# Seven half products for eight in the z columns of an input projection

## The chip, the cores and the metric

The kernel runs on one core of a Trainium2 chip. The metric is device time of one execution in microseconds (us), as the median of several runs; lower is better.

## What is computed

One layer of a hybrid decoder for 520 tokens (512 of a prompt, 8 samples), all in float32. Only the part around the change is shown; after it come the router, a mixture of 32 experts and a last gated addition.

```python
a = _rmsnorm(h, norm_mix)
proj = a @ w_in                       # columns: v_pool 512, z 512, xbc 768, dt 8
pool_out, new_pool = _pool_mixer(v_pool, pool_buf, pos0, ...)
ssd_out, ... = _ssd_mixer(z, xbc, dt_raw, ...)
    # inside: y = y.reshape(n, L, SSD_WIDTH) * jax.nn.silu(z)
    #         yg = yg * lax.rsqrt(mean(yg * yg) + EPS)    (2 groups)
h = h + jnp.concatenate([pool_out, ssd_out], axis=-1) @ w_out
h = h + _hier_moe(_rmsnorm(h, norm_ffn), ...)
```

## The kernel before

Everything lives in one SBUF tensor `mem` whose regions are reused by stage. Each engine has one instruction list, written by hand; semaphores tie the lists together, so the order of the work is the order of the code in each engine's block.

The normed input stands transposed in `aT`: 8 row blocks `k` of 128 features, each with 520 tokens. The input projection makes tiles of 128 output columns. `inproj(j, k0, k1)` (L671) multiplies the row blocks k0 to k1 of tile j with `aT`, in two halves of 260 tokens (`HALF`), each half into a PSUM bank of its own: 16 products for a whole tile. Tiles 7 to 10 are v, tiles 11 to 14 (`J_Z` on) are z. The calls of `inproj` are cut into pieces and stand between other products on TensorE, so that it has work while the other engines prepare the state space part.

What TensorE does from 92 us on, in order: rest of the last v tile; first half of z tile 0; chunk states S (L792); second half of z0 and first of z1; transposes of the last state (L802) and the output sums Y (L814, L823); rest of z1; pool maps 0 and 1 (L837); z2 and half of z3; pool maps 2 and 3; rest of z3; the output projection's first four row blocks for the first token tile (`outproj_part(0, 0, 4)`, L856); the column sums for the grouped norm (L882); `outproj_part(1, 0, 4)`; then, after `s_mix_ready`, the second half of the rows.

ScalarE takes each finished z tile from PSUM through Silu into `zs` (`out(j)`, L1282 and L1283), scales the pool maps (`pool_scale`, L1360, two operations of 260 for each group), squares the gated y (L1366), and makes the norm's factor (L1380, L1384). VectorE makes `xdtE` and `cdH` (L1833 to L1837), scales `eE` (L1840), runs the chain of states `H` (L1851 to L1855), takes Y (L1858), sums the samples' outputs (`sample_sum(t)`, L1845, after `s_samp_done`), gates y with z (L1867, L1868) and writes the normed mixture (L1872).

GpSimd (POOL) runs one list from 70 us on: `pool_group(g)` (L1576 to L1593: window sums and differences for the four windows; g + 1 passes of L1584) and `sample_state(t)` (L1604 to L1609: the state update of the eight samples), in the order group 0, group 1, state 0, group 2, state 1, group 3, state 2, state 3. Each `sample_state` ends with `s_samp_done`. Later it adds the squares (L1622).

SyncE (SP) issues most transfers in order: the down matrix of expert 3 after `s_BC_eE_done`; the first half of `w_out`; stores; the second half of `w_out` when all z tiles are done (it overwrites `w_z`); and the experts' matrices from `s_mix_ready` on.

## Time and profile before

| | |
|---|---|
| median of 3 runs | 531.56 us (531.06 to 531.88) |
| profiled execution: time | 531.51 us |
| profiled execution: span | 529.7 us |
| TensorE busy | 500.3 us, 94% of the span |
| VectorE busy | 216.4 us, 41% |
| ScalarE busy | 154.7 us, 29% |
| GpSimd busy | 111.3 us, 21% |
| chain that ended last | TensorE 71%, DMA 12%, VectorE 7%, SyncE's queue 7% |

The span runs from the first instruction to the last; the execution's time has 1.8 us more around it. Shares are averages over stages: the change lies between 89 and 137 us, and what is read there is which engine's list is waited for.

### The profile page before, as it was taken

To read this page: it belongs to the slowest core of one execution; us is meant where nothing else is said; L and a number is where in the kernel's file an instruction comes from. 1 tells how busy PE (TensorE), PEld (TensorE's weight loads), DVE (VectorE), ACT (ScalarE), POOL (GpSimd) and SP (SyncE) were. 2 spreads that over 40 slices of the span, in tenths; PEclk is the share of its full clock that TensorE was granted. 3 is DMA by queue.
4 is the path that set the end of the run, shared out by engine and by line. 5 is a ranking of instruction groups with operands and counts; after the bars stand their busy time and mean duration, and the time that the engine had idled before them with its cause. 6 is when DMAs were issued, how large, how long until landed. Compare 5 with 4: busy or idle time off the path is not lost.

```text
span 529.7 us, 7868 instructions
## 1 busy us (share of the span) xinstructions
PE 500.3 (94%) x3130; PEld 304.3 (57%) x3130; DVE 216.4 (41%) x518; ACT 154.7 (29%) x318; POOL 111.3 (21%) x169
## 2 busy tenths in 40 slices
PE   5999999999999999899999999999796989999994
PEld 4888886888645445565555555555353553444443
DVE  2187597623033548762222222222211111568545
ACT  1436263202524113212222222222212124444323
POOL 0300057995201002101111111111101112021001
PEclk9999999999999999999999999999998899999998
DMA  8994000603459996799999999999999997970112
GB/s 307 388 339 129 1 1 1 239 11 69 169 202 398 418 384 236 284 403 412 414 418 414 415 415 413 418 413 418 414 417 416 415 410 282 372 301 4 39 41 80
DMA packets 42729, 149.90 MB, mean 283 GB/s; under 512 B 14748, under 2 KB 15388, under 8 KB 33572
## 3 DMA queue, kind: packets, MB, share of 16 engines
q1 hardware_dynamic: 35040, 135.89, 65.5%
q0 software_dynamic: 5152, 8.71, 4.5%
q10 hardware_dynamic: 2500, 4.79, 2.4%
q8 instruction: 25, 0.41, 0.3%
q14 instruction: 12, 0.10, 0.0%
HBM read 143.33 MB, written 17.33 MB: 303 GB/s over the span
## 4 chain that ended last, share of the span: by engine, by line
PE 71%; DMA 12%; DVE 7%; SPq 7%; ACT 1%; issue 1%; POOLq 0%; ACTq 0%; POOL 0%; DVEq 0%
PE PS L1114 14%; PE PS L1227 10%; PE PS L671 10%; PE PS L856 10%; DMA mem<-in_exp_w_up 9%; PE PS L1135 7%; PE PS L642 6%; PE PS L631 4%; SPq L494 3%; SPq L498 2%; SPq L506 1%; DVE mem L1791 1%; DMA mem<-choice_rows 1%; PE PS L1121 1%; DMA mem<-in_w_a 1%
## 5 line engine op out<-in xcount | busy, mean ns | idle before, releaser
L1114 PE MATMUL PS<-mem 128*64 128x256 f32 x512 | 121.9, 393 | 9.3 <-DMA mem<-in_exp_w_up 9.0
L1115 PE MATMUL PS<-mem 128*64 128x256 f32 x512 | 121.9, 393 | 0.0
L1114 PEld LDWEIGHTS PS<-mem 128*64 128x64 f32 x512 | 69.5, 141 | 45.9 <-DMA mem<-in_exp_w_up 9.1
L671 PE MATMUL PS<-mem 128*128 128x260 f32 x320 | 73.2, 385 | 0.0
L1115 PEld LDWEIGHTS PS<-mem 128*64 128x64 f32 x512 | 69.5, 141 | 0.0
L671 PEld LDWEIGHTS PS<-mem 128*128 128x128 f32 x320 | 59.9, 190 | 10.6 <-issue 1.5
L2106 DVE TENSOR_TENSOR mem<-PS,mem 64x256 f32<-64x256 f32 x32 | 13.7, 428 | 124.0 <-ACT mem L1435 123.8
L1135 PE MATMUL PS<-mem 128*64 128x512 f32 x256 | 62.0, 605 | 1.1 <-ACT mem L1441 0.7
L856 PE MATMUL PS<-mem 128*128 128x512 f32 x128 | 57.5, 599 | 0.0
L1227 PE MATMUL PS<-mem 128*128 128x512 f32 (+1 forms) x144 | 56.0, 546 | 0.0
L1435 ACT ACTIVATE mem<-PS 64x256 f32<-64x256 f32 x32 | 12.1, 377 | 106.3 <-PE PS L1115 106.3
L1227 PEld LDWEIGHTS PS<-mem 128*128 128x128 f32 x144 | 27.0, 190 | 26.6 <-issue 25.8
L631 PEld LDWEIGHTS PS<-mem 128*128 128x128 f32 (+4 forms) x254 | 30.1, 168 | 20.3 <-issue 17.6
L631 PE MATMUL PS<-mem 128*128 128x128 f32 (+4 forms) x254 | 38.7, 282 | 1.3 <-DVE mem L2146 0.8
L1440 ACT ACTIVATE mem<-PS 64x512 f32<-64x512 f32 x32 | 18.9, 591 | 68.1 <-PE PS L1135 66.0
L856 PEld LDWEIGHTS PS<-mem 128*128 128x128 f32 x128 | 23.5, 190 | 25.6 <-issue 25.4
L1645 POOL DMA_INDIRECT choice_rows<-mem,out_all x13 | 13.1, 1011 | 110.6 <-ACT mem L1441 101.5
L642 PE MATMUL PS<-mem 128*128 128x260 f32 x128 | 31.0, 407 | 5.7 <-DMA mem<-in_w_a 5.7
L1557 POOL TENSOR_TENSOR mem<-mem 128x1 f32<-128x1 f32 (+1 forms) x20 | 4.4, 219 | 144.1 <-ACT mem L1392 55.7
L642 PEld LDWEIGHTS PS<-mem 128*128 128x128 f32 x128 | 25.8, 204 | 10.0 <-DMA mem<-in_w_a 5.6
L1135 PEld LDWEIGHTS PS<-mem 128*64 128x64 f32 x256 | 15.5, 136 | 23.6 <-issue 18.3
L1641 POOL DMA_INDIRECT mem<-u_rows,idx_all x16 | 16.3, 1017 | 57.2 <-PE PS L631 46.1
(296 smaller groups left out, 547.7 us busy)
## 6 DMA issues: line engine op xcount, KB each, us to landing
mem<-in_exp_w_down SPq DMA_DIRECT2D x32, 1024.0 KB, 24.1
mem<-in_exp_w_gate SPq DMA_DIRECT2D x32, 1024.0 KB, 22.6
mem<-in_exp_w_up SPq DMA_DIRECT2D x32, 1024.0 KB, 22.2
mem<-in_w_out SPq DMA_DIRECT2D x2, 2048.0 KB, 7.5
mem<-in_ple_gate_w SPq DMA_DIRECT2D x2, 2048.0 KB, 17.7
mem<-choice_rows SPq DMA_DIRECT2D x4, 1024.0 KB, 14.9
mem<-in_x_prompt SPq DMA_DIRECT2D x4, 512.0 KB, 14.2
mem<-in_w_v SPq DMA_DIRECT2D x1, 2048.0 KB, 24.8
```

What stands on the lines that cost most here:

```text
L494: sp.dma_start(gu[slot][:, 0:KT, :], a["exp_w_gate"][src_e].rearrange("a (p k) f -> p (a k) f", p=P)).then_inc(w_full[slot], 16)
L631: return pe.transpose(dst, src, ident[0:n, 0:n])
L642: ins = pe.matmul(PS[A_BANKS[j][h]][:, 0:HALF], COLS[j][2][:, k, :], xg[k // 4][:, k % 4, h * HALF:(h + 1) * HALF], start=(k == 0), stop=( ...
L671: ins = pe.matmul(PS[b + h][:, 0:HALF], w[:, k, :], aT[:, k, h * HALF:(h + 1) * HALF], start=(k == 0), stop=(k == KT - 1))
L856: return pe.matmul(PS[OUT_BANKS[i][h]][:, :], mix_col(k, ORDER[i]), w_out[:, k, h * 512:(h + 1) * 512], start=(k == 0), stop=(k == KT - 1))
L1114: pe.matmul(PS[0][0:S, 0:FF], rows_k, gu[slot][:, k, :], start=(k == 0), stop=(k == KT - 1))
L1115: ins = pe.matmul(PS[1][S:2 * S, 0:FF], rows_k, gu[slot][:, KT + k, :], start=(k == 0), stop=(k == KT - 1))
L1135: ins = pe.matmul(PS[4 + h][h * S:(h + 1) * S, :], actT[:, s % 2, f * S:(f + 1) * S], dn[slot][:, f, h * 512:(h + 1) * 512], start=(f == 0 ...
L1227: ins = pe.matmul(PS[4 if q else 2 * (i % 2) + h][:, 0:w], uTr[:, i % 2, k * P:(k + 1) * P], w_ple[h][:, k, q * w:(q + 1) * w], start=(k = ...
L1440: A(ysb[rows, s // 2, 0:512], PS[4][0:S, :], ACT.Copy)
L1641: pool.indirect_dma_start(G[:, q, :], None, u_dram, bass.IndirectOffsetOnAxis(ap=idx, axis=0), bounds_check=TOK - 1, oob_is_err=False).the ...
L2106: tt(act_tok[:, s % 2, :], PS[1][S:2 * S, 0:FF], sg[:, s % 2, :], ALU.mult).then_inc(s_act_ready, 1)
```

## The change

The four z tiles are taken as two pairs (p = 0, 1). A pair's product is cut in two in each direction: two column tiles (l_1*, l_2*), two halves of the 1024 features (4 row blocks each), two token halves. That needs eight half products of 4 matmuls each; the change forms seven, after Strassen's method in the form with shared sums. With l_ij the weight block of column tile i and feature half j, and a_jh the input block of feature half j and token half h:

- sums: z1 = l_21 + l_22, z2 = z1 - l_11, z3 = l_11 - l_21, z4 = l_12 - z2 for each pair (`z_columns(p)`, 128x512 each), and t1 = a_12 - a_11, t2 = a_22 - t1, t3 = a_22 - a_12, t4 = t2 - a_21 once for both (`z_tokens`, 128x1040 each);
- products: P_11 = l_11 a_11, P_12 = l_12 a_21, P_S2 = z2 t2, P_S3 = z3 t3, P_S1 = z1 t1, P_S4 = z4 a_22, P_22 = l_22 t4 (`z_product`);
- results: c11 = P_11 + P_12, u2 = P_11 + P_S2, u3 = u2 + P_S3, u4 = u2 + P_S1, c22 = u3 + P_S1, c12 = u4 + P_S4, c21 = u3 - P_22 (`z_add`, 128x260, the product read from PSUM, the other term and the result in `zs`).

ScalarE copies P_11 out of PSUM (`take_first`) and applies Silu in place to each finished quarter (`z_silu`). All sums are VectorE's; one semaphore, `s_xdtE_z`, counts them in the order of `Z_ORDER` (`z_count`). The load of the down matrix of expert 3 moves behind the second half of `w_out`, since its place in SBUF now holds t1 and t2.

```diff
--- before.py
+++ after.py
@@ -55,6 +55,17 @@
+Z_ORDER = ["t123", "s0", "u2_0", "c11_0", "u3_0", "t4", "u4_0", "c22_0", "c12_0", "s1", "c21_0",
+           "u2_1", "c11_1", "u3_1", "u4_1", "c22_1", "c12_1", "c21_1"]
+P_11, P_12, P_S2, P_S3, P_S1, P_S4, P_22 = range(1, 8)
+Z_BANKS = [[2, 3, 0, 1, 2, 3, 0], [1, 2, 3, 0, 1, 0, 1]]
+def z_count(name):
+    return NC_ + 1 + Z_ORDER.index(name)
 def gu_slot(b):
@@ -221,6 +232,11 @@
         dx = tri[:, 3 * P:3 * P + 4 * (2 * NS + 1)].rearrange("p (t b) -> p t b", b=2 * NS + 1)
+        zt = [at(r, 4, HALF) for r in (R_d3 + 7 * DTN + P, R_d3 + 7 * DTN + P + 4 * HALF, R_dt, R_xbc + 1024)]
+        zsum = [[at(R_gu + 6144 + 512 * i, 4, P) for i in range(4)],
+                [at(r, 4, P) for r in (R_row, R_row + 512, R_xbc + 1024 + 4 * HALF, R_xbc + 1536 + 4 * HALF)]]
...
@@ -513,8 +529,6 @@
             w_rows = a["w_out"][0].rearrange("(k p) n -> p k n", p=P)
-            sp.wait_ge(s_BC_eE_done, 2)
-            load_down(dn_slot(3), bass.ds(3, 1))
             sp.wait_ge(s_inproj_done, J_Z)
@@ -524,8 +538,9 @@
                              hs[:, t].rearrange("p (b n) -> p b n", n=NST)).then_inc(st_hs, 16)
-            sp.wait_ge(s_inproj_done, len(COLS))
+            sp.wait_ge(s_inproj_done, J_Z + 14)
             sp.dma_start(w_out[:, 4:KT, :], w_rows[:, 4:KT, :]).then_inc(ld_wo1_pp, 16)
+            load_down(dn_slot(3), bass.ds(3, 1))
@@ -783,17 +798,38 @@
             inproj(J_V + 3, 4, KT)
-            inproj(J_Z, 0, 4)
-            pe.wait_ge(s_xdtE_ready, NC_)
+            def z_rows(p, i):
+                return w_z[:, 0:4, (2 * p + i) * P:(2 * p + i + 1) * P], w_z[:, 4:KT, (2 * p + i) * P:(2 * p + i + 1) * P]
+            def z_product(p, n, left, right):
+                bank = PS[Z_BANKS[p][n - 1]]
+                for k in range(4):
+                    ins = pe.matmul(bank[:, 0:HALF], left[:, k, :], right[:, k, :], start=(k == 0), stop=(k == 3))
+                ins.then_inc(s_inproj_done, 1)
+            (a_11, a_12), (a_21, a_22) = [[aT[:, k:k + 4, h * HALF:(h + 1) * HALF] for h in range(2)] for k in (0, 4)]
+            pe.wait_ge(ld_w[1], 32)
+            pe.wait_ge(s_inproj_out, 6)
+            z_product(0, P_11, z_rows(0, 0)[0], a_11)
+            z_product(0, P_12, z_rows(0, 0)[1], a_21)
+            pe.wait_ge(s_xdtE_z, NC_)
             pe.wait_ge(s_eE_out, 3)
             for c in range(NC_):
                 for g in range(2):
                     ins = pe.matmul(PS[4 + c // 2][64 * g:64 * g + 64, (c % 2) * 256:(c % 2) * 256 + 256],
                                     Btok[:, c, 64 * g:64 * g + 64], xdtE[:, c, 256 * g:256 * g + 256], start=True, stop=True)
             ins.then_inc(s_S_done, 1)
-            inproj(J_Z, 4, KT)
-            inproj(J_Z + 1, 0, 4)
+            pe.wait_ge(s_inproj_out, 7)
+            pe.wait_ge(s_xdtE_z, z_count("s0"))
+            z_product(0, P_S2, zsum[0][1], zt[1])
+            z_product(0, P_S3, zsum[0][2], zt[2])
+            pe.wait_ge(s_inproj_out, 8)
+            z_product(0, P_S1, zsum[0][0], zt[0])
+            pe.wait_ge(s_xdtE_z, z_count("c11_0"))
+            z_product(0, P_S4, zsum[0][3], a_22)
@@ -823,7 +859,9 @@
                 ins.then_inc(s_Y_done, 2)
-            inproj(J_Z + 1, 4, KT)
+            pe.wait_ge(s_xdtE_z, z_count("t4"))
+            z_product(0, P_22, z_rows(0, 1)[1], zt[3])
+            z_product(1, P_11, z_rows(1, 0)[0], a_11)
@@ -840,12 +878,20 @@
             pool_maps(1)
-            inproj(J_Z + 2, 0, 4)
-            inproj(J_Z + 2, 4, KT)
-            inproj(J_Z + 3, 0, 4)
+            pe.wait_ge(s_xdtE_z, z_count("c22_0"))
+            z_product(1, P_12, z_rows(1, 0)[1], a_21)
+            pe.wait_ge(s_xdtE_z, z_count("s1"))
+            z_product(1, P_S2, zsum[1][1], zt[1])
+            pe.wait_ge(s_xdtE_z, z_count("c21_0"))
+            z_product(1, P_S3, zsum[1][2], zt[2])
+            pe.wait_ge(s_inproj_out, 13)
+            z_product(1, P_S1, zsum[1][0], zt[0])
             pool_maps(2)
             pool_maps(3)
-            inproj(J_Z + 3, 4, KT)
+            pe.wait_ge(s_xdtE_z, z_count("u3_1"))
+            z_product(1, P_S4, zsum[1][3], a_22)
+            pe.wait_ge(s_xdtE_z, z_count("c22_1"))
+            z_product(1, P_22, z_rows(1, 1)[1], zt[3])
@@ -873,7 +919,7 @@
             pe.wait_ge(s_mixP_ready, NG)
-            pe.wait_ge(s_inproj_out, len(COLS) - NA - 1)
+            pe.wait_ge(s_xdtE_z, z_count("c11_1"))
             outproj_part(0, 0, 4)
@@ -882,7 +928,7 @@
                 ins.then_inc(s_gn_part_done, 1)
-            pe.wait_ge(s_inproj_out, len(COLS) - NA)
+            pe.wait_ge(s_xdtE_z, z_count("c21_1"))
             outproj_part(1, 0, 4)
@@ -1278,9 +1324,16 @@
                     A(v[:, m, BUF + HALF:BUF + TOK], b0[:, 0:HALF], ACT.Copy).then_inc(s_inproj_out, 1)
-                else:
-                    A(zs[:, m, 0:HALF], a0[:, 0:HALF], ACT.Silu)
-                    A(zs[:, m, HALF:TOK], b0[:, 0:HALF], ACT.Silu).then_inc(s_inproj_out, 1)
+            def take_first(p):
+                act.wait_ge(s_inproj_done, J_Z + 7 * p + P_11)
+                A(zs[:, 2 * p, 0:HALF], PS[Z_BANKS[p][P_11 - 1]][:, 0:HALF], ACT.Copy).then_inc(s_inproj_out, 1)
+            def z_silu(name, m, h):
+                act.wait_ge(s_xdtE_z, z_count(name))
+                half = zs[:, m, h * HALF:(h + 1) * HALF]
+                A(half, half, ACT.Silu).then_inc(s_inproj_out, 1)
@@ -1347,12 +1400,16 @@
             out(J_V + 3)
-            out(J_Z)
+            take_first(0)
             act.wait_ge(s_S_done, 2)
             for g in range(2):
                 ins = A(fin[:, 2 * g:2 * g + 2, :], PS[6 + g][:, 0:2 * NST].rearrange("p (t n) -> p t n", n=NST), ACT.Copy)
             ins.then_inc(s_fin_out, 1)
-            out(J_Z + 1)
+            z_silu("c11_0", 0, 0)
+            z_silu("c22_0", 1, 1)
+            z_silu("c12_0", 0, 1)
+            z_silu("c21_0", 1, 0)
+            take_first(1)
@@ -1368,10 +1425,12 @@
             pool_scale(1)
-            out(J_Z + 2)
+            z_silu("c11_1", 2, 0)
+            z_silu("c22_1", 3, 1)
             pool_scale(2)
             pool_scale(3)
-            out(J_Z + 3)
+            z_silu("c12_1", 2, 1)
+            z_silu("c21_1", 3, 0)
             for t in range(4):
@@ -1831,10 +1890,37 @@
                 tt(xdtE[:, c, :].rearrange("p (h q) -> p h q", q=HD), xtok[:, c, :].rearrange("p (h q) -> p h q", q=HD),
-                   per_head(te, c), ALU.mult).then_inc(s_xdtE_ready, 1)
+                   per_head(te, c), ALU.mult).then_inc(s_xdtE_z, 1)
             cdv = cd.rearrange("p (c h) -> p c h", h=DTP)
             dve.tensor_copy(cdH[0:64], cdv[0:64, :, 0:4])
             step(dve.tensor_copy(cdH[64:P], cdv[64:P, :, 4:NH]))
+            def z_tokens(i, a, b):
+                return tt(zt[i], a, b, ALU.subtract)
+            def z_columns(p):
+                (l_11, l_12), (l_21, l_22) = [(w_z[:, 0:4, m * P:(m + 1) * P], w_z[:, 4:KT, m * P:(m + 1) * P]) for m in (2 * p, 2 * p + 1)]
+                z1, z2, z3, z4 = zsum[p]
+                step(tt(z1, l_21, l_22, ALU.add))
+                step(tt(z2, z1, l_11, ALU.subtract))
+                tt(z3, l_11, l_21, ALU.subtract)
+                last(tt(z4, l_12, z2, ALU.subtract), s_xdtE_z, z_count(f"s{p}"))
+            def z_add(name, n, dst, other, op=ALU.add):
+                p = int(name[-1])
+                m, h = dst
+                om, oh_ = other
+                dve.wait_ge(s_inproj_done, J_Z + 7 * p + n)
+                last(tt(zs[:, 2 * p + m, h * HALF:(h + 1) * HALF], zs[:, 2 * p + om, oh_ * HALF:(oh_ + 1) * HALF],
+                        PS[Z_BANKS[p][n - 1]][:, 0:HALF], op), s_xdtE_z, z_count(name))
+            (a_11, a_12), (a_21, a_22) = [[aT[:, k:k + 4, h * HALF:(h + 1) * HALF] for h in range(2)] for k in (0, 4)]
+            dve.wait_ge(ld_w[1], 32)
+            step(z_tokens(0, a_12, a_11))
+            z_tokens(1, a_22, zt[0])
+            last(z_tokens(2, a_22, a_12), s_xdtE_z, z_count("t123"))
             dve.wait_ge(s_eE_out, 3)
@@ -1845,6 +1931,7 @@
+            z_columns(0)
             sample_sum(0)
@@ -1853,19 +1940,44 @@
                 last(tt(H[:, c, :], H[:, c, :], PS[4 + c // 2][:, (c % 2) * 256:(c % 2) * 256 + 256], ALU.add), s_S_out, c + 1)
+            dve.wait_ge(s_inproj_out, 8)
+            z_add("u2_0", P_S2, (1, 1), (0, 0))
+            z_add("c11_0", P_12, (0, 0), (0, 0))
+            z_add("u3_0", P_S3, (1, 0), (1, 1))
+            last(z_tokens(3, zt[1], a_21), s_xdtE_z, z_count("t4"))
+            z_add("u4_0", P_S1, (0, 1), (1, 1))
+            z_add("c22_0", P_S1, (1, 1), (1, 0))
+            z_add("c12_0", P_S4, (0, 1), (0, 1))
+            z_columns(1)
             for i, t in enumerate(Y_ORDER):
                 dve.wait_ge(s_Y_done, i + 1)
                 stt(y[:, t, :], xc[:, t, 0:SEQ], dx[:, t, NS:NS + 1], PS[4 + t][:, :], ALU.mult, ALU.add).then_inc(s_yp_out, 1)
-            for t in range(1, 4):
-                sample_sum(t)
+            sample_sum(1)
+            z_add("c21_0", P_22, (1, 0), (1, 0), ALU.subtract)
+            sample_sum(2)
+            dve.wait_ge(s_inproj_out, 13)
+            z_add("u2_1", P_S2, (1, 1), (0, 0))
+            z_add("c11_1", P_12, (0, 0), (0, 0))
+            z_add("u3_1", P_S3, (1, 0), (1, 1))
+            sample_sum(3)
+            z_add("u4_1", P_S1, (0, 1), (1, 1))
+            z_add("c22_1", P_S1, (1, 1), (1, 0))
             dve.wait_ge(s_ys_out, 4)
             dve.wait_ge(s_yp_out, 4)
             for t in range(4):
                 step(stt(ys[:, t, :], xc[:, t, SEQ:TOK], dx[:, t, NS:NS + 1], ys[:, t, :], ALU.mult, ALU.add))
-            for t in range(4):
-                dve.wait_ge(s_inproj_out, J_Z - NA + t + 1)
+            def gate_y(t):
+                dve.wait_ge(s_inproj_out, (11, 12, 16, 17)[t])
                 tt(y[:, t, :], y[:, t, :], zs[:, t, 0:SEQ], ALU.mult)
                 last(tt(ys[:, t, :], ys[:, t, :], zs[:, t, SEQ:TOK], ALU.mult), s_gated, t + 1)
+            gate_y(0)
+            gate_y(1)
+            z_add("c12_1", P_S4, (0, 1), (0, 1))
+            gate_y(2)
+            z_add("c21_1", P_22, (1, 0), (1, 0), ALU.subtract)
+            gate_y(3)
             for t in range(4):
```

In the rows below, which show order alone, L numbers of the change are those of the changed program.

TensorE, from z tile 2 to the first output product, before (L671 z products, L837 pool maps, L856 output products):

```order
L671 MATMUL PS<-mem 128x260 [waits s_inproj_out,ld_w1]
L671 MATMUL PS<-mem 128x260 x15
L671 MATMUL PS<-mem 128x260 [waits s_inproj_out,ld_w1]
L671 MATMUL PS<-mem 128x260 x7
L837 MATMUL PS<-mem 128x260 [waits s_mixP_ready,s_m_ready]
...
L671 MATMUL PS<-mem 128x260 x8
L856 MATMUL PS<-mem 128x512 [waits s_inproj_out,s_mixP_ready,ld_wo0]
```

and the same place in the change, from pool map 3 on (L809 z products, L875 pool maps, L902 output products):

```order
L875 MATMUL PS<-mem 128x260 [waits s_mixP_ready,s_m_ready]
L875 MATMUL PS<-mem 128x260
L809 MATMUL PS<-mem 128x260 [waits s_xdtE_z]
L809 MATMUL PS<-mem 128x260 x3
L809 MATMUL PS<-mem 128x260 [waits s_xdtE_z]
L809 MATMUL PS<-mem 128x260 x3
L902 MATMUL PS<-mem 128x512 [waits s_xdtE_z,s_mixP_ready,ld_wo0]
```

The eight matmuls that waited for nothing are now P_S4 and P_22 of pair 1, and each waits for VectorE.

VectorE, from the copies of `cdH` to the start of the chain of states, in the change (L1899 `z_tokens`, L1926 the scaling of `eE`, L1905 to L1908 `z_columns(0)`, L1931 `sample_sum(0)`):

```order
L1896 COPY mem<-mem 64x16
L1899 TENSOR_TENSOR mem<-mem 128x1040 [waits ld_w1,own_dve]
L1899 TENSOR_TENSOR mem<-mem 128x1040 [waits own_dve]
L1899 TENSOR_TENSOR mem<-mem 128x1040
L1926 TENSOR_TENSOR mem<-mem 128x384 [waits s_eE_out,s_xdtE_z]
L1926 TENSOR_TENSOR mem<-mem 128x384 x3
L1905 TENSOR_TENSOR mem<-mem 128x512
L1906 TENSOR_TENSOR mem<-mem 128x512 [waits own_dve]
L1907 TENSOR_TENSOR mem<-mem 128x512 [waits own_dve]
L1908 TENSOR_TENSOR mem<-mem 128x512
L1931 TENSOR_REDUCE mem<-mem 128x8 [waits s_samp_done,s_xdtE_z]
L1938 COPY mem<-PS 128x256 [waits s_tails_ready,s_S_done]
```

Before, only the four products of 384 and the sum stood between the copies and the chain of states.

VectorE, from the taking of Y to the samples' last terms, in the change (L1954 Y, L1931 `sample_sum(1)` to `sample_sum(3)`, L1916 `z_add`):

```order
L1954 SCALAR_TENSOR_TENSOR mem<-mem,PS 128x512 [waits s_Y_done] x3
L1931 TENSOR_REDUCE mem<-mem 128x8 [waits s_samp_done]
L1916 TENSOR_TENSOR mem<-mem,PS 128x260 [waits s_inproj_done]
L1931 TENSOR_REDUCE mem<-mem 128x8 [waits s_samp_done,s_xdtE_z]
L1916 TENSOR_TENSOR mem<-mem,PS 128x260 [waits s_inproj_done,s_inproj_out]
L1916 TENSOR_TENSOR mem<-mem,PS 128x260 [waits s_inproj_done,s_xdtE_z] x2
L1931 TENSOR_REDUCE mem<-mem 128x8 [waits s_samp_done,s_xdtE_z]
L1916 TENSOR_TENSOR mem<-mem,PS 128x260 [waits s_inproj_done]
L1916 TENSOR_TENSOR mem<-mem,PS 128x260 [waits s_inproj_done,s_xdtE_z]
L1968 SCALAR_TENSOR_TENSOR mem<-mem 128x8 [waits s_yp_out,s_ys_out,s_xdtE_z]
```

Before, the three sums of samples stood in one row behind Y with nothing between them that TensorE waits for; now u4_1 and c22_1 stand behind the last of them.

## Rows read from the trace of the kernel before

**Rows 1.** The page: span, and busy time by engine.
```profile
span 529.7 us, 7868 instructions
PE 500.3 (94%) x3130; PEld 304.3 (57%) x3130; DVE 216.4 (41%) x518; ACT 154.7 (29%) x318; POOL 111.3 (21%) x169
```

**Rows 2.** Chain that ended last, 88 to 152 us: start, us, what.
```profile
92.03 7.21 PE PS L671 x32
...
101.12 7.21 PE PS L671 x32
...
120.19 10.52 PE PS L671 x48
...
132.47 3.51 PE PS L671 x16
135.98 6.87 PE PS L856 x16
142.84 1.75 PE PS L882 x8
```

**Rows 3.** Stretches: PE, PEld, DVE, ACT, POOL busy, PEclk, DMA share, GB/s.
```profile
120.00:130.00 10.00, 10.00 (x47) 8.66 (x47) 3.15 (x9) 1.97 (x5) 6.97 (x6) 1.00 0.18 39
...
145.00:150.00 5.00, 5.00 (x13) 2.14 (x12) 2.47 (x7) 2.93 (x5) 0.00 (x0) 1.00 0.00 0
```

**Rows 4.** Timeline of VectorE: start, us, line, operation, count.
```profile
88.26 1.23 DVE L1837 COPY mem<-mem 64x16 f32<-64x16 f32 x1
...
93.79 1.27 DVE L1840 TENSOR_TENSOR mem<-mem 128x384 f32<-128x384 f32 x1 [4.31 <-ACT mem L1348]
...
95.93 1.41 DVE L1840 TENSOR_TENSOR mem<-mem 128x384 f32<-128x384 f32 x1
97.26 0.67 DVE L1845 TENSOR_REDUCE mem<-mem 128x8 f32<-128x512 f32 x1
101.17 0.42 DVE L1851 COPY mem<-PS 128x256 f32<-128x256 f32 x1 [3.23 <-PE PS L792]
...
104.93 0.42 DVE L1855 TENSOR_TENSOR mem<-mem,PS 128x256 f32<-128x256 f32 x1
...
127.32 0.69 DVE L1845 TENSOR_REDUCE mem<-mem 128x8 f32<-128x512 f32 x1 [4.13 <-POOL mem L1609]
```

**Rows 5.** Groups of VectorE by shape, 20 to 150 us: busy us, mean ns.
```profile
L1753 DVE TENSOR_TENSOR mem<-mem 128x520 f32<-128x520 f32 x8 | 5.0, 693 | 0.0
...
L1735 DVE TENSOR_TENSOR mem<-PS,mem 128x260 f32<-128x260 f32 x4 | 1.7, 424 | 0.0
```

**Rows 6.** Timeline of POOL, where VectorE is busy beside it and where not.
```profile
94.59 0.53 POOL L1576 COPY mem<-mem 128x15 f32<-128x15 f32 x1
...
95.67 1.25 POOL L1584 TENSOR_TENSOR mem<-mem 128x526 f32<-128x526 f32 x1
...
108.43 0.20 POOL L1576 COPY mem<-mem 128x15 f32<-128x15 f32 x1
...
108.83 1.06 POOL L1584 TENSOR_TENSOR mem<-mem 128x526 f32<-128x526 f32 x1
...
126.02 1.27 POOL L1609 TENSOR_TENSOR mem<-mem 128x512 f32<-128x512 f32 x1
```

**Rows 7.** Timeline of ScalarE: a Silu of 260, and two groups of pool maps.
```profile
118.76 0.38 ACT L1283 ACTIVATE mem<-PS 128x260 f32<-128x260 f32 x1
119.35 1.95 ACT L1360 ACTIVATE mem<-PS,mem 128x260 f32<-128x260 f32 x4 [0.22 <-PE PS L837]
```

**Rows 8.** Timeline of SP: issues of transfers.
```profile
127.31 2.94 SPq L525 DMA_DIRECT2D out_ssm_s<-mem  x4
136.01 0.38 SPq L528 DMA_DIRECT2D mem<-in_w_out  x1
150.85 0.35 SPq L494 DMA_DIRECT2D mem<-in_exp_w_gate  x1
```

**Rows 9.** DMA issues: KB each, median us to landing.
```profile
mem<-in_exp_w_down SPq DMA_DIRECT2D x32, 1024.0 KB, 24.1
...
mem<-in_w_out SPq DMA_DIRECT2D x2, 2048.0 KB, 7.5
```

3 lines of the change are left out of this document (2 added, 1 removed).

## The prediction

> **What bounds the kernel now.** I read four views in this order. The page first: TensorE is busy 500.3 of 529.7 us [rows 1]. Then the chain that ended last, between 88 and 152 us: it lies on TensorE almost without a break, z products (L671) and other products following one another [rows 2]. The stretches say the same: 10.00 of 10.00 us busy at 120 to 130 us, at the full granted clock (1.00), with DMA nearly idle [rows 3]. So here TensorE's list sets the end, and a matmul less is time less, as long as nobody makes TensorE wait. Last, the timelines of the engines that now get work on which TensorE will wait. VectorE has room (3.15 of 10 us [rows 3]). GpSimd has not: its list has no gap until its last sample state ends at 126.02 + 1.27 = 127.29 us [rows 6], and VectorE's last `sample_sum` waited 4.13 us for exactly that [rows 4]. Nobody on TensorE's path waited for that sum before. In the change P_22 of pair 1 does. That is where the forecast is decided.
>
> The experts' weights begin at `s_mix_ready`, 150.85 us [rows 8], and all that follows is keyed to that and to TensorE's products. I take a shift of the output projection's start, 135.98 us [rows 2], as the shift of the end, one for one.
>
> **TensorE.** 64 matmuls become 56. The eight taken out cost what the last eight cost: 3.51 us [rows 2] (7.21 for 16 and 10.52 for 24 give 3.6 and 3.5). If nothing waits: -3.5 us, all of it behind pool maps 1, since up to there the lists have equally many matmuls.
>
> **VectorE's new work.** 256 elements with one term in PSUM take 0.42 us [rows 4], 520 in SBUF 0.693 us [rows 5]: about 1.03 ns an element over 0.15 us. So `z_columns` costs 0.69 each, eight of them 5.5 us; `z_tokens` of 1040 costs 0.69 + 520 x 1.03 ns = 1.23 us, four of them 4.9 us; 14 `z_add` of 0.42 us [rows 5] 5.9 us. 16.3 us in all; VectorE would have the room for it, if it were alone.
>
> **GpSimd's price.** It isn't alone. What one costs GpSimd: 0.19 to 0.33 us in these two pairs, beside products of 384 elements; I take 0.33 us for 512 elements, which are longer, and for a token sum that plus the 0.54 us by which it is longer again, 0.87. The sum is 8 x 0.33 + 4 x 0.87 = 6.1 us. All twelve come before GpSimd is done, so it ends at 127.29 + 6.1 = 133.4 us. Bounds: 0.15 us each (somewhat under the lesser pair) is 1.8 us; the whole duration of each, 5.5 + 4.9 = 10.4 us. I keep near the pairs because they are collisions of just these kinds.
>
> The Trainium skill (SBUF — State Buffer, Who interferes with whom) says that a VectorE instruction with two SBUF inputs contends with a GpSimd instruction that reads SBUF, for an exclusive lock under which the other fully blocks. The trace agrees in kind; taken to the letter, for the whole instruction, it is the upper bound of 10.4 us and a rival below.
>
> **From GpSimd's end to the output projection.** `sample_sum(3)` starts 0.03 us later and takes 0.69 [rows 4, 6]; u4_1 and c22_1 0.42 each and about 0.04 for each handover: 1.64 us, c22_1 is ready at 135.0. Then two ways join. TensorE runs P_22: half of 3.51 [rows 2], 1.8 us. ScalarE runs the Silu of c22_1, 0.38, and only then `pool_scale` 2 and 3, 1.95 us [rows 7], on which the output projection waits (`s_mixP_ready`): 2.4 us with the handovers. The longer one counts: 133.4 + 1.64 + 2.4 = 137.4 us, against 135.98: **+1.5 us**. A second late group hangs on the same list: P_S4 needs u3_1, which stands behind `sample_sum(2)`; it costs less than the third and is hidden under it.
>
> **VectorE's early delay.** The token sums start where the copy ended, 88.26 + 1.23 = 89.5 us. Three take 3.7 us and two wait 0.8 us for GpSimd: 94.8. The four products, 3.5 us as before: 98.3. `z_columns(0)`: 4 x 0.65 and three waits of 0.8: 103.3 us. TensorE is through with S at 101.1 (VectorE began there at 101.17 [rows 4]) and waits for s0: a stall of 2.3 us (bounds: none, if nothing collides: 89.5 + 3.7 + 2.2 + 2.8 = 98.2; 3 us if all collide). On TensorE's own list the net is -3.5 + 2.3 = -1.2 us. But GpSimd's end is the later of the two, and the stall is hidden under it. The chain of states moves by the same 2 us; its sums are done before TensorE's transposes, which moved too.
>
> **What stays hidden.** The sums of squares: gates, squares and GpSimd's two adds end, by the same durations, some 0.2 us before the output product's 6.87 us are over [rows 2]; if that cover went it would cost what it overruns, some tenths. SP: the stores of samples wait for GpSimd, 133.4 + 2.94 = 136.3 us [rows 8], and hold back `w_out`'s second half, which waits for P_22 (136.8) anyway; it lands 7.5 us later [rows 9], 144, and is read only behind two groups of output products and the sums between them, 6.87 + 1.75 + 6.87 us from 137.4 on [rows 2]. The down matrix behind it, 1024 KB (half of `w_out`'s transfer, at most 4 us), lies in the idle stretch before `s_mix_ready` (DMA share 0.00 at 145 to 150 us [rows 3]): nothing.
>
> **Sum.** 531.51 + 1.5 = 533.0 us for the profiled execution; the median of the runs is 0.05 us above it: 533.1.
>
> **Rivals.**
> - *GpSimd gives way little.* If each sum costs it 0.15 us, it ends at 129.1, c22_1 isn't late, and only the early stall stays: -1.2 us, 530.3. For it: some collisions cost GpSimd under 0.2 us [rows 6]. Against: a token sum is twice as long as any VectorE operation seen there. 15%.
> - *Nothing is late.* Both collisions are mild: -3.5, 528.0 us. It needs GpSimd done before 128.3 us, so under 1 us for twelve sums. 8%.
> - *A wash.* GpSimd loses 3.9 to 5.4 us, 0.33 to 0.45 a sum on average: the two effects cancel, 530.8 to 532.3. The turning point is 135.98 - 2.4 - 1.64 - 127.29 = 4.65 us: below it the change is faster, above it slower. The sums of weights read 512 elements without a pause and may cost less than 0.33. 26%.
> - *Whole instructions block.* 10.4 us: GpSimd ends at 137.7, the output projection starts at 141.7, +5.8, 537.3 us. Against: 1.25 instead of 1.06 us is much less than a whole operation of VectorE. 4%. (This is the page's rule read to the letter.)
> - *Forecast*, GpSimd loses 5.4 to 7.2 us: 532.3 to 534.1. 47%.
>
> **Chances.** A measurement of this kernel can tell 0.2%, 1.06 us, from no change. Slower: 0.47 less 0.05 for its lower end, plus 0.04: 0.46. Within: the wash and those 0.05, 0.31. Faster: the first two rivals, 0.23. The range holds the forecast and reaches over the wash to most of the first two rivals: 528.6 to 534.4; the likeliest case's own is 532.3 to 534.1.
>
> **What would show it.** In the profile of the change: GpSimd's last L1609-like operation ends near 133, not 127; TensorE idles 1 to 3 us behind S, waiting for VectorE; it idles again before the last z products and before the first output product; the output product starts near 137; token sums take 1.2 us alone and up to 2 beside GpSimd. The forecast is wrong if GpSimd ends before 131, or if the DMA stream behind `s_mix_ready` takes up the shift.

## The result, and the profile after

The changed kernel takes 534.71 us (median of 22 runs, 532.41 to 535.88) against 531.65 us (22 runs) before it on the same chips: ratio 1.0044 [1.0030, 1.0058], so 2.3 us slower, with 1.6 to 3.1 us as the interval (the medians alone are 3.1 us apart). Its profiled execution is 533.36 us long with a span of 531.5. The forecast was 533.1, in the range 528.6 to 534.4, slower as the likeliest case. The sign and the mechanism held. The ratio puts the change at 533.9 us against the 531.56 us from which the forecast started; the bare median of 534.71 us lies 0.3 us above the range.

The page: busy time by engine, as in [rows 1], and the chain that ended last by engine:

```profile
PE 497.3 (94%) x3114; PEld 301.2 (57%) x3114; DVE 238.8 (45%) x544; ACT 155.7 (29%) x320; POOL 117.7 (22%) x169
...
PE 65%; DMA 12%; POOL 9%; DVE 6%; SPq 4%; issue 2%; ACT 1%; POOLq 0%; ACTq 0%; DVEq 0%
```

GpSimd got no new work and is busy 6.4 us more than in [rows 1]. The chain between 88 and 152 us, which lay on TensorE [rows 2], now lies on GpSimd's rows until 133 us and passes over VectorE to TensorE. Its last pieces (start, us, what):

```profile
132.05 1.28 POOL mem L1668
133.41 0.45 DVE mem L1931
...
134.02 0.43 DVE mem L1916
134.47 0.44 DVE mem L1916
134.95 2.02 PE PS L809 x8
```

Read it as a relay: GpSimd's last sample state (L1668) ends at 133.3, `sample_sum(3)` (L1931) and the two `z_add` (L1916) follow at once, and only then does TensorE get to its last z product (L809).

TensorE's timeline before, the start of the states S and of the output projection:

```profile
99.17 1.95 PE L792 MATMUL PS<-mem 128*64 128x256 f32 x16
...
135.81 7.03 PE L856 MATMUL PS<-mem 128*128 128x512 f32 x16
```

TensorE's timeline after, from the states S (L822) to the output projection (L902), shows both waits and what each was for:

```profile
98.66 1.95 PE L822 MATMUL PS<-mem 128*64 128x256 f32 x16
103.56 7.25 PE L809 MATMUL PS<-mem 128*128 128x260 f32 x32 [2.95 <-DVE mem L1908]
...
131.28 1.92 PE L809 MATMUL PS<-mem 128*128 128x260 f32 x8
134.95 2.02 PE L809 MATMUL PS<-mem 128*128 128x260 f32 x8 [1.75 <-DVE mem L1916]
137.28 7.10 PE L902 MATMUL PS<-mem 128*128 128x512 f32 x16 [0.31 <-issue]
144.22 1.92 PE L928 MATMUL PS<-mem 128*128 128x260 f32 x8
```

The first stall, 2.95 us, is for the last sum of weight columns (L1908); the second, 1.75 us, for c22_1. VectorE's timeline, with new token sums (L1899) and column sums (L1905 to L1908):

```profile
89.02 4.52 DVE L1899 TENSOR_TENSOR mem<-mem 128x1040 f32<-128x1040 f32 x3
93.57 4.85 DVE L1926 TENSOR_TENSOR mem<-mem 128x384 f32<-128x384 f32 x4
98.34 0.68 DVE L1905 TENSOR_TENSOR mem<-mem 128x512 f32<-128x512 f32 x1
99.06 1.43 DVE L1906 TENSOR_TENSOR mem<-mem 128x512 f32<-128x512 f32 x1
...
101.88 1.53 DVE L1908 TENSOR_TENSOR mem<-mem 128x512 f32<-128x512 f32 x1
...
133.41 0.69 DVE L1931 TENSOR_REDUCE mem<-mem 128x8 f32<-128x512 f32 x1 [2.88 <-POOL mem L1668]
```

The first column sum took 0.68 us and the same operation behind it 1.43: a good 0.7 us of waiting inside a busy row. GpSimd's side, the same lines beside VectorE's sums (first and third row) and without such a sum beside them (second and fourth):

```profile
90.39 2.05 POOL L1663 TENSOR_TENSOR mem<-mem 128x512 f32<-128x512 f32 x1
...
107.36 1.04 POOL L1663 TENSOR_TENSOR mem<-mem 128x512 f32<-128x512 f32 x1
...
109.60 2.14 POOL L1665 TENSOR_TENSOR mem<-mem 128x512 f32<-128x512 f32 x1
...
125.88 1.26 POOL L1665 TENSOR_TENSOR mem<-mem 128x512 f32<-128x512 f32 x1
```

L1665 took 2.14 us beside the lone token sum and 1.26 alone: that one sum cost GpSimd 0.88 us.

ScalarE's timeline from c22_1 to the output product (a Silu, then the last two groups of pool maps):

```profile
134.93 0.42 ACT L1336 ACTIVATE mem<-mem 128x260 f32<-128x260 f32 x1 [4.40 <-DVE mem L1916]
135.25 1.93 ACT L1417 ACTIVATE mem<-PS,mem 128x260 f32<-128x260 f32 x4
```

SP's timeline, the issues that answer to [rows 8]:

```profile
133.34 3.30 SPq L539 DMA_DIRECT2D out_ssm_s<-mem  x4
137.00 0.49 SPq L542 DMA_DIRECT2D mem<-in_w_out  x1
...
152.39 0.34 SPq L510 DMA_DIRECT2D mem<-in_exp_w_gate  x1
```

`w_out`'s second half goes out 1.0 us later than in [rows 8], the first gate matrix 1.5.

The first rows of a span lie differently in time between executions by some tenths of a microsecond, so distances from the start of S are compared from here on. S to the first output product: 36.64 us before (99.17 to 135.81 by TensorE's timeline; the chain of [rows 2] counts a matmul only from the end of the one before it, so 135.98), 38.62 after, **+1.98 us**. S to the first load of an expert's gate matrix: 51.68 before, 53.73 after, +2.05. S to the end of GpSimd's last sample state: 28.12 before, 34.66 after, +6.54.

### The profile page after: what moved, and what is told of

Read it like the earlier page. It is cut to its first block, busy times and chain, and to the rows that moved or that the text cites. A ratio compares the mean times of both kernels' runs of the same rounds, so it can differ in the third digit from the quotient of the medians.

```text
span 531.5 us, 7878 instructions
## 1 busy us (share of the span) xinstructions
PE 497.3 (94%) x3114; PEld 301.2 (57%) x3114; DVE 238.8 (45%) x544; ACT 155.7 (29%) x320; POOL 117.7 (22%) x169
## 4 chain that ended last, share of the span: by engine, by line
PE 65%; DMA 12%; POOL 9%; DVE 6%; SPq 4%; issue 2%; ACT 1%; POOLq 0%; ACTq 0%; DVEq 0%
PE PS L1160 15%; PE PS L1273 10%; PE PS L902 10%; DMA mem<-in_exp_w_up 9%; PE PS L1181 8%; PE PS L657 6%; PE PS L646 5%; PE PS L686 3%; POOL mem L1643 2%; SPq L510 2%; DVE mem L1850 1%; POOL mem L1665 1%; DMA mem<-choice_rows 1%; POOL mem L1668 1%; POOL mem L1663 1%
## 5 line engine op out<-in xcount | busy, mean ns | idle before, releaser
L902 PE MATMUL PS<-mem 128*128 128x512 f32 x128 | 57.6, 599 | 0.3 <-issue 0.3
L686 PE MATMUL PS<-mem 128*128 128x260 f32 x192 | 44.3, 386 | 0.0
L1273 PEld LDWEIGHTS PS<-mem 128*128 128x128 f32 x144 | 27.0, 190 | 26.6 <-issue 25.8
L686 PEld LDWEIGHTS PS<-mem 128*128 128x128 f32 x192 | 35.8, 190 | 6.4 <-issue 0.9
L902 PEld LDWEIGHTS PS<-mem 128*128 128x128 f32 x128 | 23.4, 190 | 26.2 <-issue 26.1
L657 PE MATMUL PS<-mem 128*128 128x260 f32 x128 | 30.7, 403 | 5.4 <-DMA mem<-in_w_a 5.4
L657 PEld LDWEIGHTS PS<-mem 128*128 128x128 f32 x128 | 25.5, 201 | 9.9 <-DMA mem<-in_w_a 5.7
L809 PE MATMUL PS<-mem 128*128 128x260 f32 x112 | 25.8, 385 | 4.7 <-DVE mem L1908 2.9
```

The source lines that it names most:

```text
L657: ins = pe.matmul(PS[A_BANKS[j][h]][:, 0:HALF], COLS[j][2][:, k, :], xg[k // 4][:, k % 4, h * HALF:(h + 1) * HALF], start=(k == 0), stop=( ...
L686: ins = pe.matmul(PS[b + h][:, 0:HALF], w[:, k, :], aT[:, k, h * HALF:(h + 1) * HALF], start=(k == 0), stop=(k == KT - 1))
L809: ins = pe.matmul(bank[:, 0:HALF], left[:, k, :], right[:, k, :], start=(k == 0), stop=(k == 3))
L902: return pe.matmul(PS[OUT_BANKS[i][h]][:, :], mix_col(k, ORDER[i]), w_out[:, k, h * 512:(h + 1) * 512], start=(k == 0), stop=(k == KT - 1))
L1273: ins = pe.matmul(PS[4 if q else 2 * (i % 2) + h][:, 0:w], uTr[:, i % 2, k * P:(k + 1) * P], w_ple[h][:, k, q * w:(q + 1) * w], start=(k = ...
```

## The experiments

All distances are from the start of S, as differences from the kernel before: "output" to the first output product, "gate load" to the first load of an expert's gate matrix, "GpSimd" to the start of the last operation of its last sample state. The medians stand against those of the kernel before on the same chip.

| kernel | output | gate load | GpSimd | median us | ratio [95%] |
|---|---|---|---|---|---|
| the change | +1.98 | +2.05 | +6.54 | 534.71 | 1.0044 [1.0030, 1.0058] |
| e1_sums_last | +1.16 | +1.51 | +7.71 | 531.99 | 0.9999 [0.9977, 1.0022] |
| e2_columns_early | +1.98 | +2.05 | +6.53 | 534.56 | 1.0042 [1.0018, 1.0067] |
| e3_both_orders | +0.97 | +1.32 | +7.52 | 534.55 | 1.0052 [1.0030, 1.0075] |
| e4_no_sums | -3.49 | -3.49 | -0.02 | 529.28 | 0.9932 [0.9907, 0.9957] |
| e5_no_wait_version | -3.50 | -2.44 | +7.31 | 530.49 | 0.9979 [0.9960, 0.9998] |
| e6_four_sums_more | +5.50 | +5.56 | +10.05 | 538.97 | 1.0131 [1.0111, 1.0152] |
| e7_four_reductions_more | +2.00 | +2.07 | +6.56 | 534.68 | 1.0049 [1.0027, 1.0071] |
| e8_moved_load_alone | 0.00 | -0.01 | -0.03 | 532.10 | 0.9998 [0.9980, 1.0016] |
| e9_split_gates | -3.50 | -2.74 | +6.70 | 530.55 | 0.9964 [0.9945, 0.9982] |
| e10_change_again | +1.98 | +2.05 | +6.53 | 533.97 | 1.0031 [1.0011, 1.0051] |
| e11_sums_unused | 0.00 | 0.00 | +6.70 | 531.43 | 0.9978 [0.9959, 0.9996] |

The theory: the twelve sums that read both inputs from SBUF hold GpSimd up, and TensorE's last z product waits for GpSimd's last sample state. Rivals: VectorE's own work is too long (its early stall is what costs), or the moved load is.

### e4_no_sums: the twelve sums left out

It leaves out all sums of tokens and weights (the products run on plain tiles), so the z columns are not the reference's.

```diff
-            z_product(0, P_S2, zsum[0][1], zt[1])
...
+            z_product(0, P_S2, z_rows(0, 1)[0], a_12)
...
-                step(tt(z1, l_21, l_22, ALU.add))
-                step(tt(z2, z1, l_11, ALU.subtract))
-                tt(z3, l_11, l_21, ALU.subtract)
-                last(tt(z4, l_12, z2, ALU.subtract), s_xdtE_z, z_count(f"s{p}"))
+                last(dve.tensor_copy(idle[:, 4:5], eps), s_xdtE_z, z_count(f"s{p}"))
```

> The twelve sums of weights and tokens are left out (a one-column copy gives each signal), and the products that would read them read plain weights and inputs, so the z columns are not the reference's. TensorE's list and the 14 sums of products stay. Theory G: GpSimd ends near 127.3 us again (what is left of its delay is the shared reads of the kernel before), no wait of TensorE is left, the output product starts at about 132.3 us and the time is 3 to 3.6 us under the kernel before, 5 us under the change. A rival, that the 14 sums of products or the finer cuts on TensorE cost by themselves, expects less than 2.5 us under the kernel before.

Measured: 0.9932, the output product 3.49 us earlier, GpSimd on its old time. Eight matmuls are worth 3.5 us here, and all the rest of the change (14 `z_add`, the order, the moved load) costs nothing beside them. The loss sits in the twelve sums. Whether it comes by VectorE's own time or by GpSimd's, this run doesn't tell.

### e2_columns_early: the early stall taken away

```diff
             last(z_tokens(2, a_22, a_12), s_xdtE_z, z_count("t123"))
+            z_columns(0)
             dve.wait_ge(s_eE_out, 3)
...
-            z_columns(0)
             sample_sum(0)
```

> Only the order on VectorE differs from the change: the four sums of pair 0's weights stand ahead of the scaling of eE and no longer behind it. Both theories: TensorE's wait of 2.95 us behind S goes or falls under 1 us. Theory G: GpSimd still ends near 133 us, so the wait ahead of P_22 of pair 1 grows by as much, the output product starts near 137.3 as in the change, and the time is within 0.5 us of the change. Theory V: the output product starts 2 to 3 us earlier and the time falls by 2 to 3 us.

TensorE's timeline of e2_columns_early:

```profile
99.28 1.95 PE L822 MATMUL PS<-mem 128*64 128x256 f32 x16
101.16 5.53 PE L809 MATMUL PS<-mem 128*128 128x260 f32 x24
109.26 3.38 PE L809 MATMUL PS<-mem 128*128 128x260 f32 x8 [2.58 <-DVE mem L1916]
...
135.56 2.02 PE L809 MATMUL PS<-mem 128*128 128x260 f32 x8 [0.39 <-DVE mem L1916]
137.90 7.11 PE L902 MATMUL PS<-mem 128*128 128x512 f32 x16 [0.31 <-issue]
```

The wait behind S is gone, and the output product starts just as late, 38.62 us behind S. The wait moved to c11_0, whose sum is queued behind the chain of states, and eight z products there ran at half speed (3.38 us for 8, against 1.92). All of it is swallowed by the late wait, which shrinks from 1.75 to 0.39. Where the early stall lies doesn't matter: GpSimd's end decides. The ratio, 1.0042, is that of the change, as forecast; VectorE's early stall as the whole cost would have made it 2 to 3 us less.

### e1_sums_last: the late wait taken away

```diff
-            sample_sum(2)
             dve.wait_ge(s_inproj_out, 13)
...
-            sample_sum(3)
             z_add("u4_1", P_S1, (0, 1), (1, 1))
             z_add("c22_1", P_S1, (1, 1), (1, 0))
+            sample_sum(2)
+            sample_sum(3)
```

> Only the order on VectorE differs from the change: the samples' sums 2 and 3 stand behind c22_1 and no longer ahead of u2_1 and u4_1. Theory G (GpSimd's late end is what the output projection waits for): GpSimd still ends near 133 us, P_22 of pair 1 starts right behind P_S4 at about 133.1 instead of 134.95, the output product at about 135 instead of 137.3; the gates, still behind the last sum, may then hold up the column sums by about 1 us. 1 to 2 us less than the change, 0 to -1 us against the kernel before. Theory V (the early wait for the sums of weights is the whole cost): within 0.5 us of the change, since that wait stays.

TensorE's timeline of e1_sums_last:

```profile
103.81 8.94 PE L809 MATMUL PS<-mem 128*128 128x260 f32 x32 [2.94 <-DVE mem L1908]
...
133.22 3.67 PE L809 MATMUL PS<-mem 128*128 128x260 f32 x16
136.73 7.03 PE L902 MATMUL PS<-mem 128*128 128x512 f32 x16
```

A stretch of the same execution (PE, PEld, DVE, ACT, POOL busy, PEclk, DMA share, GB/s):

```profile
105.00:108.50 3.50, 3.50 (x10) 2.70 (x9) 3.26 (x8) 0.00 (x0) 3.19 (x7) 0.52 0.00 0
```

The last two z products now run as one row of 16: the late wait is gone, though GpSimd ends a full microsecond later than in the change. (That microsecond is another wait: GpSimd's last operation stood 1.09 us until VectorE's sum of the state before, now placed late, was done. So the +7.71 here and the +7.52 of e3_both_orders aren't the price of the twelve sums alone.) But the 32 z products behind the early stall took 8.94 us instead of 7.25: the granted clock was 0.52 from 105.0 to 108.5 us, the lower level of 1.2 GHz, after a wait that had ended at 103.81. That is 1.7 us of the +1.16; without it the output product would start 0.5 us earlier than before the change, which is what the eight matmuls (-3.5) and the early stall (+2.94) leave. So the output product came at 136.73 and not at the expected 135. The whole time was that of the kernel before, 0.9999, where 0 to 1 us less was expected.

### e3_both_orders: both edits

The diff is the two above together.

> Both reorderings of the two runs before together. Theory G: with neither wait, TensorE reaches the output product near 132.5 us; the gates, which still wait for GpSimd's last sample state at 133 us, then hold the column sums up by 2 to 3 us, so about 1.5 to 2.5 us less than the change and 0 to -1 us against the kernel before: the gain is eaten by a third place that waits for GpSimd. Theory V: the same as with the early sums alone, 2 to 3 us less than the change.

The expected start near 132.5 us did not come: 137.17, 37.61 us behind S. Taking both waits away takes neither: the late one is gone, but the early one has moved to c11_0 (2.57 us) as in e2_columns_early, half clock included. A wait that had been hidden under GpSimd's end is now the one that shows. The time missed its forecast too: 1.0052, no better than the change, where 1.5 to 2.5 us less were expected. The trace doesn't explain that, since by its distances this kernel is 0.2 us ahead of e1_sums_last, whose ratio is 0.9999. The mean granted clock was 0.987 or more in 10 of 12 runs of e1_sums_last and in none of these 10; why is open.

### e6_four_sums_more and e7_four_reductions_more: the dose

Both put four extra VectorE operations over 1040 columns where VectorE is idle and TensorE waits for none of them; one reads two SBUF inputs, the other one.

```diff
             z_add("c21_0", P_22, (1, 0), (1, 0), ALU.subtract)
+            for i in range(4):
+                step(tt(at(R_gu + 6144, 4, HALF), a_12, a_11, ALU.subtract))
```

In e7_four_reductions_more the last line is:

```diff
+                step(dve.tensor_reduce(at(R_gu + 6144, 4), a_12, AX.X, ALU.add))
```

> The change with four more sums of 128x1040 on VectorE, both inputs in SBUF, result unused, behind c21_0, where VectorE waits some 7 us for GpSimd anyway. Theory G: each holds GpSimd up by 0.8 to 1 us, GpSimd ends 3.2 to 4 us later, the output product and the time come as much later than in the change (536 to 538 us). Rival (GpSimd is late for another reason, such as the order of its own list, or VectorE's load as such): no more than 0.5 us later, since VectorE is idle there.

> As the run before, but with four reductions over the same 1040 columns, about as long, with one input in SBUF. Theory G: GpSimd isn't held up, and the time is the change's within 0.5 us. Rival (VectorE's load as such): as late as with the four sums.

VectorE's timeline of e6_four_sums_more, the four extra sums:

```profile
121.66 6.00 DVE L1958 TENSOR_TENSOR mem<-mem 128x1040 f32<-128x1040 f32 x4
```

GpSimd's timeline of e6_four_sums_more beside them:

```profile
122.09 0.88 POOL L1648 TENSOR_TENSOR mem<-mem 128x8 f32<-128x8 f32 x1
123.05 1.22 POOL L1649 TENSOR_SCALAR mem<-mem 128x8 f32<-128x8 f32 x1
124.36 1.16 POOL L1650 TENSOR_TENSOR mem<-mem 128x8 f32<-128x8 f32 x1
125.47 1.09 POOL L1651 TENSOR_TENSOR mem<-mem 128x512 f32<-128x512 f32 x1
126.63 1.08 POOL L1652 COPY mem<-mem 128x1 f32<-128x1 f32 x1
```

VectorE's timeline of e7_four_reductions_more, the extra reductions:

```profile
121.83 5.05 DVE L1958 TENSOR_REDUCE mem<-mem 128x4 f32<-128x1040 f32 x4
```

GpSimd's timeline of e7_four_reductions_more beside them:

```profile
122.25 0.20 POOL L1648 TENSOR_TENSOR mem<-mem 128x8 f32<-128x8 f32 x1
122.54 0.24 POOL L1649 TENSOR_SCALAR mem<-mem 128x8 f32<-128x8 f32 x1
122.86 0.20 POOL L1650 TENSOR_TENSOR mem<-mem 128x8 f32<-128x8 f32 x1
...
124.19 0.19 POOL L1652 COPY mem<-mem 128x1 f32<-128x1 f32 x1
```

An 8-element product of 0.20 us took 0.88, a 0.24 one 1.22: GpSimd waits out the sum under way. The four sums cost it (0.88 - 0.20) + (1.22 - 0.24) + (1.16 - 0.20) + (1.08 - 0.19) = 3.51 us, and the output product starts 3.52 us later than in the change: one for one. (The time, 1.0131, came out somewhat above the expected 538 us.) Four reductions, 5.05 us of VectorE, cost GpSimd and the end nothing. So it isn't how busy VectorE is that counts, and whoever delays GpSimd here delays the end.

The two kinds differ in two things: the sums read two inputs from SBUF, and they write 1040 elements where a reduction writes 4. The kernel before tells the two apart. Its taking of Y (L1858) reads one term from PSUM and writes 512 elements to SBUF; beside it, in the timelines of VectorE and GpSimd:

```profile
114.80 1.41 DVE L1858 SCALAR_TENSOR_TENSOR mem<-mem,PS 128x512 f32<-128x512 f32 x2 [1.24 <-PE PS L823]
...
115.41 0.20 POOL L1589 TENSOR_TENSOR mem<-mem 128x8 f32<-128x8 f32 x1
115.70 0.24 POOL L1590 TENSOR_SCALAR mem<-mem 128x8 f32<-128x8 f32 x1
```

GpSimd's short operations keep their 0.20 and 0.24 us. So it isn't the writing that holds GpSimd up, and what is left is the second input from SBUF.

### e11_sums_unused and e8_moved_load_alone: sums without the Strassen products

Both start from the kernel before, with all 64 matmuls. e8 only moves the down matrix's load behind `w_out`'s second half; e11 also adds the twelve sums in the change's order and lets nobody use them (and `w_out`'s second half waits until Y is taken, so that it doesn't overwrite what they read).

```diff
             sp.dma_start(w_out[:, 4:KT, :], w_rows[:, 4:KT, :]).then_inc(ld_wo1_pp, 16)
+            load_down(dn_slot(3), bass.ds(3, 1))
```

And in e11_sums_unused, on VectorE:

```diff
+            step(z_tokens(0, a_12, a_11))
+            z_tokens(1, a_22, zt[0])
+            step(z_tokens(2, a_22, a_12))
             dve.wait_ge(s_eE_out, 3)
...
+            z_columns(0)
             sample_sum(0)
...
+            step(z_tokens(3, zt[1], a_21))
+            z_columns(1)
             for i, t in enumerate(Y_ORDER):
```

> The kernel before with only the load of expert 3's down matrix moved behind the second half of w_out. Predicted: nothing, within 0.2%, since it lies in the idle stretch before the experts' first loads. Rival: it pushes these loads and costs up to 2.5 us.

> The kernel before with the moved load and the twelve sums of weights and tokens on VectorE, at the change's places in its list, results unused; TensorE's list is untouched. Theory G: GpSimd ends at about 133 us as in the change, but nothing on TensorE's list waits for it or for the sums, so the output product starts where it did (135.8 us) and the time stays within 0.2% of the kernel before (at most 0.5 us more at the column sums). Rival (the sums cost wherever they are): 2 us or more.

The moved load does nothing, 0.9998, as forecast. With the unused sums GpSimd is 6.70 us late, as in the change, and the output product starts to the hundredth where it did: TensorE's list doesn't wait for GpSimd. The delay of GpSimd costs only because the change hangs P_22 on it. The ratio is 0.9978 [0.9959, 0.9996], 0.2% faster with an interval clear of 1, although no distance moved. So a ratio 0.2% off 1 proves nothing here without a shift in the trace beside it.

### e10_change_again: the change, measured anew

> The change once more, unaltered, for a second profile and more times. If the half clock after the wait of 2.9 us behind S is what splits its times into two groups, this profile has either no stretch at half clock there and a time near 533 us, or one of about 3.4 us and a time about 1.7 us longer; GpSimd ends near 133.3 us and the waits are 2.9 and 1.75 us in both. If the groups come from elsewhere, both kinds of profile are alike between 98 and 115 us.

The distances are those of the first profile within a hundredth, and the ratio is 1.0031 [1.0011, 1.0051]. The expected division of the times by half clock behind S isn't what its trace shows: this profiled execution was long (538.45 us), had the full clock at 90 to 110 us, and lost time later, as its stretches say (columns as in e1's):

```profile
90.00:110.00 20.00, 17.07 (x129) 13.64 (x128) 19.48 (x23) 2.63 (x6) 18.98 (x19) 1.00 0.29 106
200.00:250.00 50.00, 47.35 (x375) 28.77 (x375) 31.47 (x117) 11.07 (x21) 7.54 (x10) 0.90 0.82 305
```

Four matmuls of 512 elements (L1047) took 3.76 us at 212.80, against 1.95 in the change's first profile. So how low the clock falls, and where, differs from execution to execution, in the untouched part too. From the first gate load to the end of the span, which the change left alone, the traces need 378.85 us before, 379.11 in the change, 383.58 here, 378.53 in e9_split_gates.

### e5_no_wait_version and e9_split_gates: nobody on TensorE waits for GpSimd

> All sums stay; only orders and one copy differ from the change: pair 0's sums of weights first, c11_0 ahead of the chain of states (P_11 is copied twice by ScalarE, so c11_0 and u2_0 don't depend on each other), the scaling of eE behind the chain, Y taken ahead of pair 1's sums of weights, the samples' sums behind c22_1, and y's prompt part gated ahead of them. Theory G, with the clock (TensorE's waits are what the change loses; after a wait of 2.6 us or more the granted clock may fall to half for some 3.4 us, which costs 1.7 us more): no wait of TensorE over 0.7 us between 98 and 140 us, no stretch at half clock there, GpSimd's end still near 133 us, the output product 3 to 3.5 us earlier than in the kernel before, time 527.5 to 529.5 us. A rival, that the twelve sums cost by themselves wherever they stand, expects no less than the kernel before.

> As the version without waits (e5), but the squares no longer wait as a whole for the samples' part: ScalarE squares the prompt part of the first three tiles as soon as it is gated, and VectorE gates the samples of all four tiles ahead of the prompt part of the last. Theory G: what e5 lost, 0.4 us of waiting plus some more ahead of and in the column sums (L928 at 140.0 us in place of 139.4), was the third place that waits for GpSimd's last sample state; now GpSimd's adds start some 0.8 us earlier, the experts' first loads start 0.5 to 1 us earlier than in e5, and the time is 0.5 to 1 us under e5. If that place didn't count, the time is e5's.

The core of e5_no_wait_version's diff: the first column sums and c11_0 come before the chain of states, eE's scaling behind it, and the sample sums behind what TensorE waits for.

```diff
-            dve.wait_ge(s_eE_out, 3)
-            for j in range(4):
-                tt(eE[:, j, P:SEQ], eE[:, j, P:SEQ], xc[:, 5, P:SEQ], ALU.mult).then_inc(s_eC_ready, 1)
...
             z_columns(0)
+            dve.wait_ge(s_inproj_out, 8)
+            z_add("c11_0", P_12, (0, 0), (0, 0))
             sample_sum(0)
...
             z_add("u4_1", P_S1, (0, 1), (1, 1))
             z_add("c22_1", P_S1, (1, 1), (1, 0))
...
+            gate_prompt(0)
+            gate_prompt(1)
+            sample_sum(2)
             z_add("c12_1", P_S4, (0, 1), (0, 1))
+            gate_prompt(2)
             z_add("c21_1", P_22, (1, 0), (1, 0), ALU.subtract)
+            sample_sum(3)
```

e9_split_gates gives ScalarE the prompt's gates and the samples' apart, so that its squares begin on what is ready. TensorE's timeline of e5_no_wait_version:

```profile
101.28 7.28 PE L809 MATMUL PS<-mem 128*128 128x260 f32 x32
...
129.04 3.67 PE L809 MATMUL PS<-mem 128*128 128x260 f32 x16
132.55 7.03 PE L902 MATMUL PS<-mem 128*128 128x512 f32 x16
140.01 2.39 PE L928 MATMUL PS<-mem 128*128 128x260 f32 x8 [0.43 <-POOL mem L1683]
```

No wait between S and the output product but one of 0.64 us for ScalarE (0.63 before), and the product starts 3.50 us earlier than before the change: the whole worth of the eight matmuls. Then a third place waits for GpSimd. The sums over all columns (L928) need its two adds (L1683), which stand behind the squares of the late samples. From the output product's start to the end of L928 are now 9.85 us, 8.79 before: 1.06 us, just what is given back by the gate load; in e9_split_gates it is 0.76. At the gate load both are ahead of both kernels, by 2.44 and 2.74 us of the kernel before. Their times say it less clearly: 0.9964 [0.9945, 0.9982] for e9, and 0.9979 for e5, which is no more than e11_sums_unused showed without any shift. The 527.5 to 529.5 us expected of e5 were missed (median 530.49), and so was GpSimd's end near 133: it came at 135.17, since the gates of the prompt, which read both inputs from SBUF, now stand beside the last sample state. That the split gates are worth 0.3 us stands in the distances; the medians (530.49, 530.55) don't tell the two apart, so the expected half to one microsecond was missed.

## Why the prediction was right, step by step

- **TensorE, -3.5 us**: right. e4_no_sums -3.49, e5_no_wait_version -3.50.
- **GpSimd's price, 6.1 us**: 6.54 measured, 6.70 with the sums unused. Its two prices were a token sum at 0.87 (0.88 in the change, 3.51 / 4 = 0.88 in e6) and a column sum at 0.33, which (6.54 - 4 x 0.88) / 8 puts at 0.38. This division is an estimate: only the lone token sum stands by itself in a row. GpSimd's end was forecast at 133.4 and came at 133.32, in an execution whose S began 0.5 us earlier. The ends of the range, 1.8 and 10.4 us, are excluded: the second was the Trainium skill's rule of an exclusive lock (SBUF — State Buffer, Who interferes with whom) taken as a whole VectorE operation lost to GpSimd each time. e6 shows that lock on GpSimd's short operations (1.22 us for 0.24), and GpSimd loses only what is left of the sum when its own turn comes; the twelve sums together cost it 6.5 of the 10.4 us. One sentence of the prediction was too narrow: it puts the waiting down to two inputs from SBUF, but the 16-element copy that it counts among the cases (1.23 us [rows 4], 0.17 for its like just before) has only one.
- **From GpSimd's end to the output product**: 1.64 us forecast to c22_1, 1.57 measured (133.32 to 134.89); then 2.4 forecast by ScalarE, 2.39 measured (to 137.28). The profile books the last 0.31 us before the output product as issue; that ScalarE was the longer of the two ways is read from the ends, its last row at 135.25 + 1.93 = 137.18, P_22 at 136.97. P_S4 waited for nothing, as forecast.
- **VectorE's early delay, s0 at 103.3**: 103.41, and the stall 2.95 us, forecast 2.3. The two times agree by luck, since S starts 0.5 us earlier in this execution (98.66 for 99.17), and VectorE's list with it: measured from S, s0 came 4.75 us behind and not 4.1. Two terms were off and partly cancelled. The three token sums took 4.5 us for 5.3; the four products with `eE`, taken at 3.5 us "as before", took 4.85. The stall was hidden under GpSimd's end, as said: e2_columns_early.
- **What was to stay hidden**: SP and the moved load (e8_moved_load_alone); the sums of squares (L928 at 144.22 without a wait). The load lies where forecast: at 145 to 150 us the DMA share is 0.47, where [rows 3] has 0.00.

```profile
145.00:150.00 5.00, 5.00 (x16) 2.70 (x15) 0.93 (x3) 4.13 (x7) 0.00 (x0) 1.00 0.47 193
```

- **Sum, +1.5 us**: +1.98 in the trace. From GpSimd's old end at 28.12 behind S the output product now starts 6.54 + 1.57 + 2.39 us later, where before it started at 36.64: 28.12 + 10.50 - 36.64 = 1.98, so nothing else is in it. GpSimd's price was 0.4 us too small, and 0.17 came from reading the old start as 135.98 instead of 135.81; the tail's 0.08 went the other way.
- **Where the median stands.** The ratio's 2.3 us [1.6, 3.1], and the 1.7 us [0.6, 2.7] of e10, both hold the trace's 1.98: no further term is needed. That the bare medians are 3.1 us apart in one comparison and 1.6 in the other goes at least in part with the clock, for which the sum had no term. Runs with a mean granted clock under 0.987 are longer, 533.2 to 533.6 us for the kernel before, against 531.4 to 531.7 with the higher clock. The change has more of them, 19 of 22, and 9 of 12 in e10 beside 12 of 29 of the kernel before. Of its runs at the higher clock there are three in each comparison, with medians of 533.57 and 533.85 us, 1.8 to 2.4 above the kernel before; but one of them took 535.5, so the mean clock isn't all. Whether the change's waits bring the falls isn't shown. In e1, e2 and e3 a fall stands behind a wait. But e1 kept a high clock in 10 of 12 runs with the early stall in place, e10's fall came 100 us later, and e8_moved_load_alone and e11_sums_unused, whose TensorE lists are those of the kernel before, show a fall at 210 to 220 us (0.83 and 0.84) that the trace of the kernel before has not.

The rivals "GpSimd gives way little", "nothing is late" and "whole instructions block" are out by GpSimd's row. The wash needed a loss of 3.9 to 5.4 us on GpSimd, with 4.65 as its turning point; it lost 6.54.

## What to carry to other kernels

Before you move work onto an engine with room, look who shares its memory and whether that engine has room too; VectorE had 6.85 of 10 us free, GpSimd beside it none until its list was through. Price each two-SBUF-input operation on VectorE at what it takes from a saturated GpSimd, and then ask who waits at GpSimd's end: the same 6.5 us cost nothing where nobody on TensorE waited for them (e11) and, in the change, turned a gain of 3.5 us into a loss of 2. The eight matmuls showed their 3.5 us at the output product only when no product stood behind a sum of samples or behind late column sums in VectorE's list (e5). A wait hidden under another isn't paid for by the one that you remove, so undo them together, and then look for a third.

## What the runs showed of the hardware

- A VectorE sum of 1040 elements from two SBUF inputs holds a short GpSimd operation until it is over: 1.22 us for 0.24. Four of them cost GpSimd 3.51 us; four reductions of as many elements, one input each, cost 0.00. VectorE pays when it is the second: the four sums took it 6.00 us, where the forecast's estimate of 1.23 us each makes 4.9, and nearly all of the difference is in the fourth (2.18 us; the others 1.24 each), which started 0.02 us after GpSimd's product of 512 elements.
- In these sums the second input from SBUF is what counts. Reductions of 1040 elements with one input, and operations that write 512 elements but take one term from PSUM left GpSimd's short operations at 0.20 and 0.24 us. But one input isn't always safe: in the kernel before a copy of 16 elements took VectorE 1.23 us for 0.17, beside GpSimd's product of 512 elements.
- After waits of 2.57 to 2.94 us TensorE's granted clock fell from 2.4 to 1.2 GHz for some 3.4 us in e1, e2 and e3, at a price of 1.7 us on its list; after waits of 2.93 to 2.95 us in the change, e6, e7 and e10 it did not. One profile doesn't tell whether it comes.
